# A chunked recurrence with paired keys and paired tokens on 128 partitions

### What does this kernel compute?

```python
def rwkv_scan(s0, r, w, k, v, kk, a, reverse):
    def step(S, inp):
        r_t, w_t, k_t, v_t, kk_t, a_t = inp
        S = (S * w_t[:, :, None, :]
             - jnp.einsum('bhvk,bhk->bhv', S, kk_t)[..., None] * (kk_t * a_t)[:, :, None, :]
             + v_t[..., None] * k_t[:, :, None, :])
        return S, jnp.einsum('bhvk,bhk->bhv', S, r_t)
```

### What does the change do?

K and B of a chunk stand next to each other in a row, so one product over a 128-column tile gives both key products. The tokens of chunk `ck` keep K and V on partition half `ck` and B and U on the other half, so that K with V and B with U become one product over 128 rows. V is turned twice, because U takes the place of one copy. The unit diagonal E1D, the copy of U and G, and the preparation on VectorE follow the new places.

```diff
-        TOK = [mix[:, b:b + 512].rearrange("p (a t) -> p a t", a=4) for b in pb]
+        TOK = [mix[:, b:b + 640] for b in pb]
+        KB = [[mix[:, b + 256 * ck:b + 256 * ck + 128] for ck in range(2)] for b in pb]
+        VU = [[mix[:, b + 384 + 128 * ck:b + 512 + 128 * ck] for ck in range(2)] for b in pb]
...
+        E1D = [mix[:, b + 1792:b + 2048].rearrange("p (h c t) -> p h c t", h=2, c=2) for b in pb]
...
-        LP = [mix[:, b + 768:b + 1280].rearrange("p (h a t) -> p h a t", h=2, a=4) for b in pb]
-        UG = [mix[:, b + 1536:b + 1792].rearrange("p (h a t) -> p h a t", h=2, a=2) for b in pb]
+        LP = [mix[:, b + 896:b + 1408].rearrange("p (h c a t) -> p h c a t", h=2, c=2, a=2) for b in pb]
+        G_ = heads(128)
...
+        def g_and_u(p, ck):
+            at, step = pb[p] + 128, 256 + 128 * ck
+            return mix[rows_of[1 - ck], at:at + 2 * step].rearrange("p (a s) -> p a s", a=2)[:, :, 0:128].rearrange(
+                "p a (h t) -> p h a t", h=2)
...
+                              for cut in (slice(0, 4, 3), slice(1, 3))]
+        alpha = (mixv(17600, 2 * T).rearrange("p (a t) -> p a t", a=2), a1)
+
+        def keys_at(ht, d, t, ck):
+            at = 256 * (d * T // 128 + t) + 128 * ck
+            return keys_of[ht][:, at:at + 128]
+
+        def a_and_r(ht, d, t, ck, hs):
+            at, step = d * T + 128 * t + 64 * (1 - ck), 2 * T + 64 * (2 * ck - 1)
+            return row_of[ht].rearrange("p a t -> p (a t)")[hs, at:at + 2 * step].rearrange(
+                "p (a s) -> p a s", a=2)[:, :, 0:64]
         xin = mix[:, 0:5 * D].rearrange("p (a t) -> p a t", a=5)
         crow = mix[0:16, 5 * D:5 * D + 128]
         xo = mix[:, 3840:3840 + 5 * D].rearrange("p (a t) -> p a t", a=5)
...
                         e.wait_ge(lp_sb.sem, lp_sb.upto(l, 4 * g + n + 1))
-                        nc.gpsimd.tensor_tensor(E1D[p], LP[p][:, :, BA, :],
-                                                eye64[:, :].unsqueeze(1).to_broadcast([128, 2, 64]), ADD).then_inc(
-                                                    diag_sb(), 1)
+                        nc.gpsimd.tensor_tensor(E1D[p], LP[p][:, :, :, PA, :],
+                                                eye64[:, :].unsqueeze(1).unsqueeze(1).to_broadcast([128, 2, 2, 64]),
+                                                ADD).then_inc(diag_sb(), 1)
...
                     def products(g, n):
 
                         p, ht, d, t = GROUPS[g][n]
-                        H, A_, R_, K_, B_ = row_of[ht]
                         e.wait_ge(tok_sb.sem, tok_sb.upto(l, 4 * g + n + 1))
-                        tiles = [(hd, rows_of[hd], rows_of[ck], rows_of[1 - ck],
-                                  slice(128 * t + 64 * ck, 128 * t + 64 * ck + 64)) for ck in range(2) for hd in range(2)]
-                        for hd, hs, cs, os, c in tiles:
-                            mm(ps[2 * p + hd][cs, 128:256], H[hs, B_ + d, c], H[hs, d:d + 3:2, c], start=True, stop=True)
-                        for hd, hs, cs, os, c in tiles:
-                            mm(ps[2 * p + hd][cs, 256:320], H[hs, A_ + d, c], H[hs, B_ + d, c], start=True, stop=True)
-                        for hd, hs, cs, os, c in tiles:
-                            last = mm(ps[2 * p + hd][cs, 0:128], H[hs, K_ + d, c], H[hs, d:d + 3:2, c], start=True, stop=True)
+                        tiles = [(hd, rows_of[hd], ck, rows_of[1 - ck]) for ck in range(2) for hd in range(2)]
+                        for hd, hs, ck, os in tiles:
+                            mm(ps[2 * p + hd][:, 128 * ck:128 * ck + 128], keys_at(ht, d, t, ck)[hs, :],
+                               a_and_r(ht, d, t, ck, hs), start=True, stop=True)
+                        for hd, hs, ck, os in tiles:
+                            last = mm(ps[2 * p + hd][os, 256:320], a_and_r(ht, d, t, ck, hs)[:, 0, :],
+                                      keys_at(ht, d, t, ck)[hs, 64 * (1 - ck):64 * (2 - ck)], start=True, stop=True)
                         last.then_inc(prod_ps(), 1)
 
                     def token_tiles(g, n):
 
                         p, ht, d, t = GROUPS[g][n]
-                        H, A_, R_, K_, B_ = row_of[ht]
                         if g in (0, 3) and p == 3:
                             e.wait_ge(s0_sb.sem, s0_sb.upto(l, 2 * ht + 2))
                         if g == 3 and p == 3:
                             e.wait_ge(fin_sb.sem, fin_sb.upto(l, 1))
                         c = slice(128 * t, 128 * t + 128)
                         b0, b1 = ps[2 * p], ps[2 * p + 1]
-                        tr(b0[:, 256:384], H[:, A_ + d, c], ident)
-                        tr(b0[:, 384:512], H[:, K_ + d, c], ident)
-                        tr(b1[:, 256:384], H[:, B_ + d, c], ident)
+                        tr(b0[:, 384:512], keys_at(ht, d, t, 0), ident)
+                        tr(b1[:, 0:128], row_of[ht][:, d, c], ident)
+                        tr(b1[:, 128:256], keys_at(ht, d, t, 1), ident)
+                        tr(b1[:, 256:384], ush[:, 4 + ht, c], ident)
...
                                start=True, stop=True)
                         for hd, ck, cs, os in halves:
-                            last = mm(ps[2 * p][cs, 64 * hd:64 * hd + 64], D1[p][cs, hd, :], LP[p][cs, hd, BA, :],
+                            last = mm(ps[2 * p][os, 64 * hd:64 * hd + 64], D1[p][os, hd, :], LP[p][os, hd, ck, PA, :],
                                       start=True, stop=True)
                         last.then_inc(left_ps(), 1)
...
-                                    last = mm(ps[2 * p][own_, c], LP[p][own_, hd, KA, :], TOK[p][own_, tV, c],
+                                    hd, ck, cs, os = halves[i]
+                                    last = mm(ps[2 * p][own_, c], LP[p][cs, hd, ck, PA, :], VU[p][ck][cs, c],
                                               start=True, stop=True)
                                     if i == 3:
                                         last.then_inc(left_ps(), 1)
...
                             p, ht, d, t = group[n]
-                            e.wait_ge(ug_sb.sem, ug_sb.upto(l, base + n + 1))
-                            tiles = [(rows_of[hd], hd, ps[2 * p + ck], rows_of[ck], slice(64 * hd, 64 * hd + 64))
+                            e.wait_ge(ug_sb.sem, ug_sb.upto(l, 2 * (base + n + 1)))
+                            tiles = [(rows_of[hd], hd, ck, ps[2 * p + ck], rows_of[1 - ck], slice(64 * hd, 64 * hd + 64))
                                      for hd in range(2) for ck in range(2)]
-                            for o, hd, b, r, ho in tiles:
-                                mm(b[o, 0:128], UG[p][r, hd, 0, :], b_and_br(p, r, hd), start=True, stop=True)
-                            for o, hd, b, r, ho in tiles:
-                                mm(b[o, 128:192], TOK[p][r, tK, ho], TOK[p][r, tV, ho], start=True, stop=False)
-                            for o, hd, b, r, ho in tiles:
-                                mm(b[o, 128:192], TOK[p][r, tB, ho], UG[p][r, hd, 1, :], start=False, stop=True)
-                            for o, hd, b, r, ho in tiles:
-                                mm(b[o, 192:256], TOK[p][r, tV, ho], LP[p][r, hd, KR, :], start=True, stop=False,
-                                   skip_group_check=True)
-                            for o, hd, b, r, ho in tiles:
-                                last = mm(b[o, 192:256], UG[p][r, hd, 1, :], LP[p][r, hd, BR, :], start=False,
-                                          stop=False, skip_group_check=True)
+                            for o, hd, ck, b, os, ho in tiles:
+                                mm(b[o, 0:128], G_[p][os, hd, :], b_and_br(p, os, hd, ck), start=True, stop=True)
+                            for o, hd, ck, b, os, ho in tiles:
+                                mm(b[o, 128:192], KB[p][ck][:, ho], VU[p][ck][:, ho], start=True, stop=True)
+                            for o, hd, ck, b, os, ho in tiles:
+                                last = mm(b[o, 192:256], VU[p][ck][:, ho], LP[p][:, hd, ck, PR, :], start=True, stop=False,
+                                          skip_group_check=True)
...
                             e.wait_ge(ar_done.sem, ar_done.upto(l, 1))
-                        act(H[:, 4:6, :], sums, ACT.Exp, scale=DECAY)
+                        act(H[:, 0:2, :], sums, ACT.Exp, scale=DECAY)
                         act(emid[:, t, :, :], mid_at[t], ACT.Exp, scale=-DECAY)
...
-                            act(TOK[p].rearrange("p (b a) t -> p b (a t)", b=2), PS[:, 2 * p:2 * p + 2, 256:512],
+                            act(TOK[p], PS[:, 2 * p:2 * p + 2, :].rearrange("p b t -> p (b t)")[:, 384:1024],
                                 ACT.Copy).then_inc(tok_sb(), 1)
 
                         def left_copy(rnd, n):
...
-                            act(UG[p].rearrange("p h a t -> p (h a t)"), ps[2 * p][:, 0:256],
-                                ACT.Copy).then_inc(ug_sb(), 1)
+                            for ck in range(2):
```

(100 more changed lines are left out.)

### What did one profiled run look like?

The page is one execution under the profiler, slowest core; times in us unless marked ns, Lnnn a source line. Parts: engine busy times, 40 slices in busy tenths (PEclk is TensorE's granted clock), DMA queues, the critical chain, the costliest instruction groups (busy, mean ns, idle before and its releaser), DMA issues. The chain is left out here.

```text
span 1853.6 us, 46184 instructions
## 1 busy us (share of the span) xinstructions
PE 1747.6 (94%) x19693; PEld 1633.2 (88%) x19693; DVE 1061.9 (57%) x2328; ACT 800.0 (43%) x1723; POOL 369.5 (20%) x306
## 2 busy tenths in 40 slices
PE   7999988889999999999999998888899999999997
PEld 5999776778899999999989987767798999999997
DVE  3444667663394573838454546676618737465563
ACT  3342555542453351525443346465316525334352
POOL 3254010122202003020324520101132020201112
PEclk9999999999999999999999999999999999999999
DMA  9653600003622313231337244000021232323311
GB/s 338 202 135 110 191 5 3 4 6 98 184 71 83 90 55 108 60 112 52 98 107 198 72 157 96 6 2 7 25 69 46 69 91 81 101 62 86 85 55 57
DMA packets 215974, 161.11 MB, mean 87 GB/s; under 512 B 21969, under 2 KB 213147, under 8 KB 215771
## 3 DMA queue, kind: packets, MB, share of 16 engines
q1 hardware_dynamic: 213818, 156.13, 28.9%
q0 software_dynamic: 1952, 2.03, 0.4%
HBM read 154.99 MB, written 3.15 MB: 85 GB/s over the span
## 5 line engine op out<-in xcount | busy, mean ns | idle before, releaser
L2619 DVE SCALAR_TENSOR_TENSOR x<-PS,mod,x 128x320 f32<-128x320 f32 (+2 forms) x240 | 90.8, 434 | 293.6 <-PE PS L1071 293.6
L1106 PE MATMUL PS<-T_hi,wsplit 128*128 128x320 f32 x768 | 169.9, 309 | 0.0
L811 POOL TENSOR_TENSOR SfR<-ring,SfR 128x768 fp32r<-128x768 f32 (+1 forms) x24 | 41.1, 1713 | 582.3 <-ACT SfR L1750 582.3
L1070 PE MATMUL PS<-in_hi,win 128*128 128x320 f32 x480 | 149.7, 320 | 1.7 <-ACT mix L1818 1.0
L1071 PE MATMUL PS<-in_hi,win 128*128 128x320 f32 x480 | 144.7, 309 | 0.0
L1070 PE MATMUL PS<-hid_hi,wsplit 128*128 128x320 f32 x440 | 133.0, 310 | 0.0
L1071 PE MATMUL PS<-hid_hi,wsplit 128*128 128x320 f32 x440 | 132.5, 309 | 0.0
L1106 PEld LDWEIGHTS PS<-T_hi,wsplit 128*128 128x128 f32 x768 | 128.5, 188 | 0.0
L1106 PE MATMUL PS<-h_hi,wsplit 128*128 128x320 f32 x576 | 127.6, 309 | 0.0
L1106 PE MATMUL PS<-T_lo,wsplit 128*128 128x320 f32 x384 | 118.7, 309 | 0.0
L2054 ACT ACTIVATE wsplit<-Sf 128x512 fp32r<-128x512 f32 x96 | 59.8, 629 | 130.1 <-DVE Sf L2669 72.3
(11 more groups left out here) (536 smaller groups left out, 5407.3 us busy)
## 6 DMA issues: line engine op xcount, KB each, us to landing
ring<-in_w_ada SPq DMA_DIRECT2D x47, 1024.0 KB, 7.9
ring<-in_ffn_w_in SPq DMA_DIRECT2D x88, 512.0 KB, 5.1
ring<-in_ffn_w_out SPq DMA_DIRECT2D x16, 768.0 KB, 4.5
ring<-in_ffn_w_out SPq DMA_DIRECT2D x16, 640.0 KB, 4.0
ring<-in_w_in SPq DMA_DIRECT2D x7, 1024.0 KB, 9.8
ring<-in_w_in SPq DMA_DIRECT2D x10, 512.0 KB, 5.7
ring<-in_w_in SPq DMA_DIRECT2D x16, 256.0 KB, 5.5
ring<-in_w_out SPq DMA_DIRECT2D x16, 256.0 KB, 6.6
```

The lines of the kernel that those rows point to most:

```text
L811: nc.gpsimd.tensor_tensor(lo, raw_w, hi, SUB).then_inc(wl_ready(), 1)
L1070: mm(lat[:, 0:TH], w, v[:, 0:TH], start=(n == 0), stop=(n == total - 1))
L1106: last = mm(bank[:, 0:TH], (w_lo if p == 1 else w_hi)[:, k, :], (v_lo if p == 2 else v_hi)[:, k, :], start=(q in (A11, A12, S1_) and k == ...
L2619: last = V.scalar_tensor_tensor(x[:, m, a:b], bank[:, at:at + b - a], mod[:, gate_at + m, s:s + 1], x[:, m, a:b], MUL, ADD)
```

### What were the times without the change?

| | |
|---|---|
| median of 3 runs | 1859.25 us (1853.97 to 1861.21) |
| the profiled execution | 1855.64 us, its span 1853.6 us |
| PE busy | 1747.6 us (94%), 19693 products |
| PEld busy | 1633.2 us (88%) |
| DVE busy | 1061.9 us (57%) |
| ACT busy | 800.0 us (43%) |
| POOL busy | 369.5 us (20%) |
| granted TensorE clock | 0.994 |

### What was expected?

No engine is full; a string of short handoffs between engines bounds each of ten groups. Costs of +1.2 against -0.5 us a group make +7 us, taken as +5 with part hidden under VectorE: 1864 us, range 1851 to 1877.

### Did it help?

The edit cost 1.0% of the run time.

The changed kernel takes 1877.57 us (median of 4, 1873.71 to 1881.54) against 1858.95 us for the kernel before (median of 4). The ratio is 1.0104, 95% interval 1.0072 to 1.0135: slower by 1%, about 19 us. The direction was as forecast; 1864 us was too low, 1877.57 lies just outside the range, and the outcome with the largest chance, within 0.5%, did not come.

A forecast was written before the change was run, and what follows sets the result against it.

The forecast's parts named there:

- the outcome with the largest chance, within 0.5%: Whole kernel: time within 0.5% of before, chance 0.51; faster by over 0.5% had 0.14, slower by over 0.5% had 0.35.
- the first term of the sum: Quads, 20 small products to 12: two rows fewer, -0.24 us per pair, about -0.5 us a group for two pairs.
- the key products, which it called level: Four products of keys: half as many, each over twice the array columns, fewer side by side, so no gain or loss.
- The price of a change of shape: TensorE: a change of tile shape costs about 0.19 us; +0.4 for two pairs' quads, +0.2 for the first pair's products.
- The token copy: ScalarE's token copy: 512 columns taking 598 ns go to 640 columns, estimate +0.1 us a group.
- The diagonal on GpSimd: GpSimd's unit diagonal doubles from 0.41 us and TensorE's round waits for its followers: up to +0.4, say +0.2 us.
- The copy of U and G in two halves: One copy of 386 ns becomes two of 64 rows; first quads start about 0.2 us later, the rest overlaps.
- the prediction's pieces: Added work per group: token copy +0.1, fifth turn +0.11, second U and G copy about 0.2, wider diagonal +0.2 us.
- the preparation on VectorE would cost nothing: VectorE's preparation keeps its number of elements, with some instructions more: cost nothing.
- The forecast's net of +5 us: Whole kernel: +7 us for ten groups, lowered to +5 because part should vanish under VectorE's work.
- the one saving in it: Fewer quad products, about -0.5 us a group, set against +1.2 us of added costs.
- +7: Ten groups together: +1.2 against -0.5, so +0.7 us a group and +7 us, before hiding under VectorE's work.

### Why the time came out above the prediction

The main cause: a row of small products merged over 128 rows or columns took TensorE longer than the two rows that it replaced, and the extra work that the pairing needs lies on a path of short handoffs. The kernel became 19 us slower (ratio 1.0104). With all small products cut back to 64x64 tiles, but the added copies kept, it took 1.0039 of the time before; with the added work cut back (one copy of U and G, a narrower copy of tokens and diagonal, four turns), but the large tiles kept, also 1.0039. With both cut back it took 0.9986, interval 0.9969 to 1.0003.

So by the times each part alone gives back about 12 us and both together 22. The intervals reach about 3 us to either side for these runs and 6 us for the changed kernel. The traces, one of each kernel, show the ten groups by themselves: 268.6 us before and 292.3 after, 273.2 with the tiles alone cut back, 280.0 with the added work alone, 267.8 with both. There the tile shapes give back 19.1 us and the added work 12.3. The two add to 31.4 where both together give 24.5; 5 of the 7 us between them lie in the middle rounds of the inversion, which neither edit touches. With these rounds left aside the two give 15.7 and 9.7 us, and both together 23.6. The even split of the times is therefore not firm: outside the groups the traces differ by up to 8 us, and they are shortest there where the granted clock was highest (1580.6 us at 0.996 and 1588.4 us at 0.991).

The step that failed is the first term of the sum: that two rows fewer in the quads (the products that build the chain's factors) are worth 0.24 us per pair, 0.5 us a group. It priced each merged row as if it were a row of 64x64 tiles at 0.12 us. When the shape stays the same, the next row starts 0.29 us after a merged one. The two merged rows take 0.67 us up to the next pair, where the four rows before took 0.46. With the count of twelve kept but all of them over 64 rows, and half of the arithmetic left out, a pair's three rows start 0.27 and 0.11 us apart and the kernel takes 1.0031. With twenty products over 64 rows in the changed kernel a pair takes 0.81 us, which is the pace of ScalarE's two copies; before the change twenty took 0.68 to 0.73, and merged into twelve they take 1.04 us. A row of merged products thus takes a little more than the two rows that it replaces (0.29 us against 0.23). The Trainium skill, TensorEngine Tiling (Array Packing), section Tiling Modes, lists two tiles for 128x64 and for 64x128 and four for 64x64; the starts of 0.29 us against 0.11 to 0.12 us agree, and are even more than twice as far apart. Whether the products or their weight loads set the 0.29 is not shown: the loads of a merged row took 0.32 to 0.37 us, those of a 64x64 row 0.21 to 0.26. The prediction had reckoned with fewer tiles side by side for the key products, which it called level, and not for the quads. The term that was meant to be -0.5 us a group, or -0.1 with its changes of shape, is +0.3 us for each of the two pairs ahead of the chain: 1.04 us a pair against 0.73. About 0.2 of this are the two changes of shape, as forecast, and 0.12 the merged rows themselves in place of -0.24.

The price of a change of shape was about right. The prediction took 0.19 us from one turn in the trace before. A row of 64x64 tiles took 0.27 to 0.28 us behind 64x128 tiles, against 0.11 to 0.12 behind its own kind, which is 0.16 us. In the quads the first merged row started 0.37 us after the 64x64 row ahead of it in place of 0.27, which is 0.10 us, and the next pair 0.38 us after the last merged row in place of 0.29, which is 0.09. The Trainium skill, TensorEngine Tiling (Array Packing), section Key Properties, says that changing the tiling mode, and not just the tile, drains TensorE; these rows agree in that each change costs time.

The key products (K and B of a chunk times A and R) were the second miss. The prediction had them level, with 0.2 us for the first pair's change of shape and the rest hidden under VectorE, which masks them (the factor products). In fact they start 0.92 us apart per pair in place of 0.60: a merged row takes 0.65 us, and the 64x64 row behind it 0.27 in place of 0.11. VectorE needs about 0.93 us a pair for two products, so it has almost no room left. In the last group but two VectorE stood idle 0.34 us for the last pair, whose products have two other rows of TensorE ahead of them. Averaged over the ten groups the third pair's factor product starts 0.29 us later behind the second's than before, and the last pair's 0.38 us later behind the third's. With only the key products cut back to 64 columns these two become 0.09 and 0, and the kernel took 1.0074. From the first factor product to the last a group grew by 0.68 us, none of which was in the sum.

The added work was near its price in the pieces, and too low in the sum. The token copy went from 598 to 706 ns as estimated (0.1). The diagonal on GpSimd went from 0.41 to 0.64 us, and the stretch in which its followers hold TensorE grew by 0.2 us a group, as forecast. Only after the change does TensorE wait for them in that round: 3.0 us in all, against none before. The copy of U and G in two halves of 380 ns each was taken as 0.2 us; with all the added work cut back the way to the first chain factor is 0.32 us a group shorter. Cutting all of it back gave 12 us where the prediction's pieces make 6 (0.1, 0.1, 0.2 and 0.2 us, ten times). In its trace the way to the first factor product is 3.1 us shorter over the ten groups, the factor products 0.9, the round that waits for GpSimd 2.0, and the way to the first chain factor 3.2. The middle rounds are 2.6 us shorter too, and 3.4 us with the tiles alone cut back, for which I have no cause; with everything cut back they are as long as before the change.

The last miss is in the chain of state products. The quads of the last two pairs stand between the chain's steps, and the prediction gave them nothing. From the first chain factor to the last state the ten groups grew by 4.3 us, from 69.7 to 74.0; with the quads alone cut back to 64 rows they took 70.0.

That the preparation on VectorE would cost nothing held within the noise: its rewritten instructions grew by 0.3 us for two heads, and with everything but the places and this preparation cut back the kernel took 0.9986. The forecast's net of +5 us also took off 2 us for work hidden under VectorE; the factor products, where it was to be hidden, grew by 6.8 us instead.

That the direction came out as forecast says little for the sum: the one saving in it was of the wrong sign, two costs were missing, and the groups grew by 23.7 us where it had +7.

### What carries over to other kernels?

Price small products by what a row of them takes at its tile shape and not by their number. Where four 64x64 tiles already ran side by side, a row merged over 128 rows took 0.29 us against 0.23 for the two rows that it replaced, and every alternation between tile shapes added 0.1 to 0.16 us to a chain of short steps. Before rearranging data for a merge, add up the copies and turns that the new places need, and look at how much slack the engine that paces the stage has left: here VectorE paced the factors at 0.93 us a pair and TensorE's 0.92 us used it up.

### What did the runs show of the hardware?

A ScalarE copy from PSUM of 64 partitions by 256 elements took 380 ns, and one of 128 partitions by 256 took 386 ns: the copy split by partitions cost twice as much. GpSimd's addition of two inputs took 0.41 us for 128 elements and 0.64 us for 256 on 128 partitions, so an estimate of its fixed part is 0.18 us (0.41 less the 0.23 that 128 more elements cost).
